# The last expert's down product by halves of the output columns

**Trace summary.** The page is one execution under the profiler, slowest core; times in us unless marked ns, Lnnn a source line. Parts: engine busy times, 40 slices in busy tenths (PEclk is TensorE's granted clock), DMA queues, the critical chain, the costliest instruction groups (busy, mean ns, idle before and its releaser), DMA issues.

```text
span 1836.4 us, 21251 instructions
## 1 busy us (share of the span) xinstructions
PE 1727.3 (94%) x8462; PEld 996.2 (54%) x8462; DVE 709.1 (39%) x1365; ACT 586.1 (32%) x1025; POOL 31.8 (2%) x58
## 2 busy tenths in 40 slices
PE   9998999999999999999999999898999889998898
PEld 8877788887878787787623222232232322232232
DVE  2584466603769999951222111121111211122112
ACT  1153122202356564650133322223222322223222
POOL 4000000000000000100000000000000000000000
PEclk9999999999999999999999999989999999899999
DMA  5330244442443443266779999999999999999996
GB/s 185 116 135 27 80 147 160 154 158 101 171 158 138 141 159 143 92 265 245 314 292 434 428 432 426 429 434 426 433 430 427 430 429 432 428 433 429 430 428 287
DMA packets 36015, 523.47 MB, mean 285 GB/s; under 512 B 3992, under 2 KB 4184, under 8 KB 5336
## 3 DMA queue, kind: packets, MB, share of 16 engines
q1 hardware_dynamic: 34704, 511.75, 68.1%
q10 hardware_dynamic: 1224, 10.50, 1.6%
HBM read 521.12 MB, written 1.12 MB: 284 GB/s over the span
## 4 chain that ended last, share of the span: by engine, by line
PE 48%; DMA 33%; DVE 13%; DVEq 3%; ACT 2%; issue 1%; ACTq 0%; SPq 0%
DMA arena<-in_experts 32%; PE psum L577 10%; PE psum L1172 8%; PE psum L1144 7%; PE psum L923 6%; PE psum L896 4%; DVE arena L2052 4%; PE psum L1005 3%; DVE arena L2040 2%; PE psum L1154 2%; DVEq L2054 1%; PE psum L661 1%; PE psum L640 1%; PE psum L876 1%; DMA arena<-in_panels 1%
## 5 line engine op out<-in xcount | busy, mean ns | idle before, releaser
L1172 PE MATMUL psum<-arena 128*34 128x512 f32 x2048 | 466.9, 608 | 54.4 <-DMA arena<-in_experts 32.2
L1172 PEld LDWEIGHTS psum<-arena 128*34 128x34 f32 x2048 | 135.9, 113 | 358.3 <-issue 319.6
L923 PE MATMUL psum<-arena 128*128 128x272 f32 x1344 | 315.6, 394 | 1.6 <-DVE arena L2260 1.6
L1679 DVE SCALAR_TENSOR_TENSOR arena<-psum,arena 34x512 f32<-34x512 f32 x64 | 44.2, 690 | 691.7 <-ACT arena L1242 691.7
L923 PEld LDWEIGHTS psum<-arena 128*128 128x128 f32 x1344 | 255.4, 191 | 57.1 <-DVE arena L2260 2.1
L1144 PE MATMUL psum<-arena 128*34 128x512 f32 x1024 | 251.2, 647 | 11.0 <-DMA arena<-in_experts 10.0
L577 PE MATMUL psum<-arena 128*128 128x256 f32 x992 | 215.4, 378 | 0.0
L577 PEld LDWEIGHTS psum<-arena 128*128 128x128 f32 x992 | 187.2, 189 | 27.6 <-issue 1.2
L1144 PEld LDWEIGHTS psum<-arena 128*34 128x34 f32 x1024 | 65.9, 120 | 184.1 <-issue 180.3
L1642 ACT ACTIVATE arena<-psum 34x512 f32<-34x512 f32 x64 | 38.0, 594 | 323.0 <-PE psum L1172 323.0
L2052 DVE SCALAR_TENSOR_TENSOR arena<-arena 128x272 f32<-128x272 f32 x240 | 112.1, 528 | 3.5
(11 more groups left out here) (425 smaller groups left out, 1434.5 us busy)
## 6 DMA issues: line engine op xcount, KB each, us to landing
arena<-in_experts SPq DMA_DIRECT2D x56, 4096.0 KB, 41.4
arena<-in_experts SPq DMA_DIRECT2D x80, 2048.0 KB, 41.7
arena<-in_panels SPq DMA_DIRECT2D x91, 1024.0 KB, 4.8
arena<-in_down_panels SPq DMA_DIRECT2D x8, 1408.0 KB, 6.2
arena<-scr ACTq DMA_DIRECT2D x4, 2176.0 KB, 9.4
out<-arena SPq DMA_DIRECT2D x4, 256.0 KB, 2.0
arena<-in_x_cols ACTq DMA_DIRECT2D x1, 548.0 KB, 5.2
arena<-in_x_cols SPq DMA_DIRECT2D x1, 544.0 KB, 4.7
```

The source lines that it names most:

```text
L923: ins = mm(pair[k][:, b, 0:T], slot8[k][:, c, b * P:(b + 1) * P], src[:, c, :], start=c == 0, stop=c == DC - 1)
L1172: ins = mm(psum[lo:lo + CAP, p % 2, :], xg[:, c, :], r_up[t % RING][:, c, :], start=c == 0, stop=c == DC - 1)
```

**Old kernel.**

| what | value |
|---|---|
| median of 3 runs | 1840.1 us (1838.98 to 1840.18) |
| span of the profiled execution, first to last instruction | 1836.4 us |
| what lies around the span, against the median | 3.7 us |
| TensorE busy | 1727.3 us (94%) |
| VectorE busy, ScalarE busy | 709.1 us (39%), 586.1 us (32%) |
| data moved | 523.47 MB, mean 285 GB/s, about 430 GB/s over the second half of the span |
| mean granted clock of TensorE | 0.968 of full speed |

**Reference program.**

```python
def expert_choice_ffn(xn, w_router, w_gate, w_up, w_down):
    cap = CAPACITY_FACTOR * T // N_EXPERTS                      # 34
    aff = jax.nn.softmax(jnp.einsum('btd,de->bte', xn, w_router), axis=-1)
    top_aff, top_idx = lax.top_k(jnp.swapaxes(aff, 1, 2), cap)
    xg = xn[bi, top_idx]
    hg = jnp.einsum('becd,edf->becf', xg, w_gate)
    hu = jnp.einsum('becd,edf->becf', xg, w_up)
    y = jnp.einsum('becf,efd->becd', jax.nn.silu(hg) * hu, w_down)
    ...  # y times top_aff, added to the picked tokens

def rms_norm_2(x, w):
    y = x * lax.rsqrt(jnp.mean(x * x, axis=-1, keepdims=True) + EPS)
    return y * w
```

**Modification.** Only the last expert and the end are touched. The down panels of expert 15 are laid out anew on the host: panels 188 and 189 hold all 2048 hidden rows (1024 each) of the left 512 output columns, panels 190 and 191 those of the right 512. In `last_down(half, part)` the eight products of a panel alternate between the two column halves of the array: even blocks of hidden rows add up in partitions 0 to 33, odd ones in partitions 64 to 97, of bank 2 (left) or bank 1 (right). The two sums are added by the scatter, which now contracts over 98 rows: `otT` is copied to partitions 0 to 33 as well, and the rows between are zeros, set with two memsets far ahead. TensorE's order at the end becomes: `last_down(0, 0)`, `turn_rows`, two products of one row that spread the gains over 128 partitions, `last_down(0, 1)`, `last_down(1, 0)`, the scatter of the left half, `last_down(1, 1)`, the scatter of the right half. Panel 191 comes in four transfers of 512 KB, with a wait for each ahead of the two products that need it.

The gains are loaded as one row of 4 KB, issued by ScalarE behind p = 1 of the last expert, and VectorE copies the spread gains from PSUM. Squares are taken for each column half, the left half's sum and its product with the gains ahead of the right half's; at the end VectorE multiplies the right half by inverse root and gains, and the left half by the inverse root alone. The right halves are stored first.

```diff
-        wfin, squared = ring[5][:, 0:D], ring[6][:, 0:D]
+        free = ring[(12 * (E - 1) + 1) % RING]
+        wfin, squared, gains = free[0:1, 0:D], free[:, D:2 * D].rearrange("p (a b) -> p a b", a=2), free[:, 2 * D:3 * D]
...
-                if together(t):
+                if t == 12 * E - 1:
+                    for j in range(4):
+                        loaded = ev(f"quarter{j}_loaded") if j < 3 else ring_loaded[t % RING]
+                        sp.dma_start(ring[t % RING][:, 1024 * j:1024 * j + 1024],
+                                     a["experts"][e, 5][:, 4096 + 1024 * j:5120 + 1024 * j]).then_inc(loaded, 16)
+                elif together(t):
...
-            sp.wait_ge(ring_done[5], (12 * E - 1) // RING)
-            sp.dma_start(wfin, a["w_norm_final_2"].rearrange("(a n) -> a n", a=1).to_broadcast([P, D])).then_inc(ev("wfin_loaded"), 16)
...
+            def last_down(half, part):
+
+                t = 12 * E - 4 + 2 * half + part
+                k = t % RING
+                for c in range(8):
+                    if t < 12 * E - 1 and c == 0:
+                        pe.wait_ge(ring_loaded[leader(t) % RING], 16 * arrivals(t))
+                    elif t == 12 * E - 1 and c == 6:
+                        pe.wait_ge(ring_loaded[k], 16 * arrivals(t))
+                    elif t == 12 * E - 1 and c % 2 == 0:
+                        pe.wait_ge(ev(f"quarter{c // 2}_loaded"), after[f"quarter{c // 2}_loaded"] + 16)
+                    f, lo = 8 * part + c, 64 * (c % 2)
+                    ins = mm(psum[lo:lo + CAP, 2 - half, :], hx[:, f, :], ring[k][:, 512 * c:512 * c + 512],
+                             start=f < 2, stop=f >= EB - 2)
+                if part:
+                    ins.then_inc(ev("halves_done"), 1)
+
+            def last_scatter(half):
+
+                pe.wait_ge(ev("ysb_ready"), after["ysb_ready"] + 2 * half + 2)
+                for tb in range(2):
+                    mm(psum[:, 4 + 2 * tb + half, :], otT[(E - 1) % 2][0:64 + CAP, tb * P:(tb + 1) * P],
+                       y_last[:, half * 512:half * 512 + 512], start=False, stop=True,
+                       skip_group_check=True).then_inc(ev("scattered"), 1)
+
+            def spread_gains(half):
+
+                mm(psum[:, 3 - 3 * half, :], one_col[0:1, 0:1].to_broadcast([1, P]), wfin[:, half * 512:half * 512 + 512],
+                   start=True, stop=True).then_inc(ev("wfin_spread"), 1)
...
                 if e:
                     pe.wait_ge(ev("ex_out"), after["ex_out"] + e)
+                if e + 1 == E:
+                    last_down(0, 0)
+                    pe.wait_ge(ev("h_ready"), after["h_ready"] + 4 * e + 4)
+                    turn_rows(psum[:, 0, :], 1)
+                    pe.wait_ge(ev("wfin_loaded"), after["wfin_loaded"] + 16)
+                    spread_gains(0)
+                    pe.wait_ge(ev("hx_copied"), 2 * e + 2)
+                    spread_gains(1)
+                    last_down(0, 1)
+                    last_down(1, 0)
+                    last_scatter(0)
+                    last_down(1, 1)
+                    last_scatter(1)
+                    return
                 down(e, 0)
...
+                        if e + 1 == E:
+                            A(otT[e % 2][0:CAP, :], psum[0:CAP, 3, 0:S], ACT.Copy)
                         A(otT[e % 2][64:64 + CAP, :], psum[0:CAP, 3, 0:S], ACT.Copy).then_inc(ev("ot_copied"), 1)
+                    if p == 1 and e + 1 == E:
+                        t = 12 * e + 1
+                        act.wait_ge(ring_done[t % RING], t // RING + 1)
+                        act.dma_start(wfin, a["w_norm_final_2"].rearrange("(a n) -> a n", a=1)).then_inc(ev("wfin_loaded"), 16)
...
+            last_rows(0)
             for tb in range(2):
-                act.wait_ge(ev("scattered"), after["scattered"] + tb + 1)
-                A(squared,
-                  psum[:, 4 + 2 * tb:6 + 2 * tb, :].rearrange("p a b -> p (a b)"), ACT.Square, accum_out=ss[:, 0, tb:tb + 1])
+                last_squares(0, tb).then_inc(ev("sums_left"), 1)
+            last_rows(1)
+            for tb in range(2):
+                act.wait_ge(ev("left_out"), after["left_out"] + tb + 1)
+                last_squares(1, tb)
                 act.drain()
-                A(ss[:, 0, tb:tb + 1], ss[:, 0, tb:tb + 1], ACT.Ln, scale=1.0 / D, bias=eps_t)
+                A(rst[:, tb:tb + 1], ss[:, 1, tb:tb + 1], ACT.Ln, bias=ss[:, 0, tb:tb + 1])
                 act.drain()
-                A(ss[:, 0, tb:tb + 1], ss[:, 0, tb:tb + 1], ACT.Exp, scale=-0.5).then_inc(ev("rfin_ready"), 1)
+                A(rst[:, tb:tb + 1], rst[:, tb:tb + 1], ACT.Exp, scale=-0.5).then_inc(ev("rfin_ready"), 1)
...
+            v.memset(xt[32:64, :], 0.0)
+            v.memset(otT[(E - 1) % 2][32:64, :], 0.0)
...
+            for half in range(2):
+                dve.wait_ge(ev("wfin_spread"), after["wfin_spread"] + half + 1)
+                CP(gains[:, half * 512:half * 512 + 512], psum[:, 3 - 3 * half, :])
+            dve.drain()
+            last_rows(0)
+            for tb in range(2):
+                dve.wait_ge(ev("sums_left"), after["sums_left"] + tb + 1)
+                TT(h_tok[:, tb, 0:512], psum[:, 4 + 2 * tb, :], gains[:, 0:512], MUL)
+                TS(ss[:, 0, tb:tb + 1], ss[:, 0, tb:tb + 1], EPS, None, ADD).then_inc(ev("left_out"), 1)
+            last_rows(1)
             for tb in range(2):
                 dve.wait_ge(ev("rfin_ready"), after["rfin_ready"] + tb + 1)
-                for half in range(2):
-                    STT(h_tok[:, tb, 512 * half:512 * half + 512], psum[:, 4 + 2 * tb + half, :], ss[:, 0, tb:tb + 1],
-                        wfin[:, 512 * half:512 * half + 512], MUL, MUL).then_inc(ev("out_ready"), 1)
+                STT(h_tok[:, tb, 512:1024], psum[:, 5 + 2 * tb, :], rst[:, tb:tb + 1], gains[:, 512:1024], MUL,
+                    MUL).then_inc(ev("out_ready"), 1)
+                TS(h_tok[:, tb, 0:512], h_tok[:, tb, 0:512], rst[:, tb:tb + 1], None, MUL).then_inc(ev("out_ready"), 1)
```

More of the change, by code:

```diff
@@ L467, in _ @@
                     expert_panel(e, q)
[L468 to L469 removed]
             for i in range(4):
[L471 removed]
+                tb, half = i // 2, 1 - i % 2
                 sp.wait_ge(ev("out_ready"), i + 1)
[L473 removed]
+                sp.dma_start(out[0][tb * P:(tb + 1) * P, 512 * half:512 * half + 512],
+                             h_tok[:, tb, 512 * half:512 * half + 512]).then_inc(ev("stored"), 16)
             sp.wait_ge(ev("stored"), 64)
@@ L1149, in scatter @@
                 pe.wait_ge(ev("ex_out"), after["ex_out"] + e + 1)
-                if e == E - 1:
-                    pe.wait_ge(ev("ex_half"), after["ex_half"] + 1)
                 for tb in range(2):
                     for half in range(2):
[L1154 to L1157, removed]
+                        mm(psum[:, 4 + 2 * tb + half, :], otT[e % 2][64:64 + CAP, tb * P:(tb + 1) * P],
+                           ysb[:, half * 512:(half + 1) * 512], start=False, stop=False, skip_group_check=True)
+            def last_down(half, part):
[22 more added lines that the diff above has]
+                   start=True, stop=True).then_inc(ev("wfin_spread"), 1)
             def expert(e):
@@ L1198, in expert @@
                 turn_rows(psum[:, 0, :], 1)
-                if e and e + 1 < E:
+                if e:
                     scatter(e - 1)
@@ L1205, in _ @@
                 expert(e)
-            scatter(E - 1)
         @block.scalar
@@ L1653, in _ @@
                 A(hx[:, 8:16, :].rearrange("p a b -> p (a b)"), psum[:, 0, 0:8 * CAP], ACT.Copy).then_inc(ev("hx_copied"), 1)
+                if e + 1 == E:
+                    break
                 t = 12 * e + 11
                 act.wait_ge(ring_done[t % RING], t // RING + 1)
-                for half in range(2 if e + 1 < E else 1):
+                for half in range(2):
                     A(ysb[:, half * 512:(half + 1) * 512], psum[64 * half:64 * half + CAP, 2, :], ACT.Copy)
@@ L2359, in _, with last_rows @@
                     scaled_tokens(e + 1)
-            dve.wait_ge(ring_done[(12 * E - 1) % RING], (12 * E - 1) // RING + 1)
-            CP(ysb[:, 512:1024], psum[64:64 + CAP, 2, :]).then_inc(ev("ex_half"), 1)
-            dve.wait_ge(ev("wfin_loaded"), after["wfin_loaded"] + 16)
+            def last_rows(half):
+                dve.wait_ge(ev("halves_done"), after["halves_done"] + half + 1)
+                CP(y_last[64:64 + CAP, 512 * half:512 * half + 512], psum[64:64 + CAP, 2 - half, :]).then_inc(ev("ysb_ready"), 1)
+            for half in range(2):
+                dve.wait_ge(ev("wfin_spread"), after["wfin_spread"] + half + 1)
[7 more added lines that the diff above has]
+            last_rows(1)
             for tb in range(2):
                 dve.wait_ge(ev("rfin_ready"), after["rfin_ready"] + tb + 1)
-                for half in range(2):
```

(7 more changed lines are left out.)

14 lines of the change are left out of this document (12 added, 2 removed).

**After the run.** Run time stayed within half a per cent, up by 0.34%.

The changed kernel takes 1846.97 us (median of 7 runs, 1842.29 to 1847.97) against 1840.04 us of the kernel before on the same chip: the ratio is 1.0034, with a 95% interval of 1.0023 to 1.0044. It is slower by about 6 us, clear of the 0.2% that can be told from no change; the forecast was 1845.0 us, and the median lies just under the top of the stated range, 1847.0.

The account below looks back on a forecast made before the run. It took one late panel, 191, and 11.0 us of work behind it to bound the end. Span 1836.4 + 2.2 (+4.5 - 2.3) + 2.8 for the clock = 1841.4, with 3.7 around it 1845.1, said 1845.0; range 1841.5 to 1847.0.

Parts of the forecast that it names:

- What bounds the end, and the order's cost: Last four panels: late panel 191 and 11.0 us behind it; TensorE's new order ends the last product 4.5 us later.
- the quarters: Panel 191's four transfers with four waits: hide nothing, cost and gain both nothing, as TensorE arrives after they land.
- The full-clock part of the sum: End of the kernel without a clock fall: +4.5 ahead of the last product, -2.3 behind it, +2.2 us.
- Behind the last product: Last product to end of span: 8.7 us against 11.0, 2.3 us gained.
- The clock: TensorE's granted clock falls to half around the second turning, costing 2.8 us; chance of the fall 0.72.
- bounds of 1.64 and 3.35: Cheap and dear price in us of a clock fall, read from scatter to down product in experts 14 and 11.
- longer and emptier: Reason given for the fall: 4.8 us without dense products around the second turning, 2.3 of them idle.
- one sign: Sign of being right: last down product some 4.5 to 8 us later than 1825.4, measured from the start of p = 3.
- The gains on ScalarE's queue: Gains' load lands within the 21.8 us available and costs nothing; rival of late gains, about 1863 us, chance 0.04.
- The rival on the other side: Panel 191 lands later: break-even from 21.8 us behind panel 187, 3.7 us faster from about 25.5; chance 0.04.
- The clock that stays: Rival: TensorE keeps full clock through the last panels, +2.2 us, 1842.3 us; chance 0.16.
- The remark that the kernel before hid such a fall: Before, the end hid a clock fall behind TensorE's wait for panel 191; after, nothing hides it.

Follow-up runs that it names:

- x1: The changed kernel with the last expert's panels used as left 0, right 0, left 1, right 1, two ahead of the second turning; 1.0014 of the kernel before.
- x2: The changed kernel with the gains spread by the transfer on SP's queue again, without one-row products and their copies; 1.0016 of the kernel before.
- x7: The changed kernel with both scatters behind the last down product and the squares behind them; 1.0022 of the kernel before.
- x8: The changed kernel with panel 191 in one transfer and one wait; 1.0031 of the kernel before.
- x3: The changed kernel with four unused products ahead of the SiLU wait and the second spread product behind panel 189; 1.0021 of the kernel before.
- x9: x2 with five unused products added in the idle time ahead of the second turning; 1.0007 of the kernel before.

**Why the prediction was right, and where it was not.**

**What bounds the end, and the order's cost: right.** The idle time was 2.22 us (2.3 worked out), no down panel waited for a transfer, and the quarters hid nothing. At full clock the one-row products take 0.95 us each (x1) where the 34-row rows gave 0.90, and two products of 98 rows 1.92 where I put 1.80. The full-clock part of the sum, +2.2 us of which +4.5 lie ahead of the last product, is borne out by x1 and x2, which differ from the change by single parts and land within 0.2 us (x1) and 0.9 us (x2) of the same arithmetic. Of these 0.9 us, 0.65 are the wait for ScalarE's copy, which the one-row products had covered and which I had not counted for x2.

How little room there was, the waits of the kernel before from 1800 us on show directly; TensorE stood 0.8 us for panel 191 (us in total, times, longest):

```profile
PE psum L1144 <- DMA arena<-in_experts: 0.8, 1, 0.8
```

**Behind the last product: right in the sum, with two misses that cancel.** 8.6 us against 8.7 worked out and 11.0 before. But the second token half's multiply came 4.6 us behind the last product, where I had 5.05, and from the end of the last multiply to the end of the span it took 2.9 us, where I had kept the 2.48 of before. The squares, the multiply of the right half and that of the left half (compare and the earlier trace rows):

```profile
1839.01 0.60 ACT L1719 ACTIVATE arena<-psum 128x512 f32<-128x512 f32 x1 [1.38 <-PE psum L1184]
...
1840.37 0.75 DVE L2450 SCALAR_TENSOR_TENSOR arena<-psum,arena 128x512 f32<-128x512 f32 x1 [2.63 <-ACT arena L1737]
...
1841.58 0.75 DVE L2450 SCALAR_TENSOR_TENSOR arena<-psum,arena 128x512 f32<-128x512 f32 x1
...
1842.25 0.48 DVE L2452 TENSOR_SCALAR arena<-arena 128x512 f32<-128x512 f32 x1
```

**The clock: the fall was right, its price too small.** I took 2.8 us between bounds of 1.64 and 3.35 from experts 14 and 11. In this execution the turning took 0.64 us more than at full clock, the one-row products 1.8 and the two panels 2.5: 4.9 us, above the upper bound. x7's execution shows 5.0, x8's 3.4, x3's 1.8. So the step that failed is the size of this term. The loss is about half of the time spent at half clock, and that time was 3.4 us in expert 14 and in x3, 6.8 in expert 11 and in x8, and 10.2 in the change and in x7: the rows that I chose hold the first two lengths and not the third. They differ in what stood behind the fall. In experts 14 and 11 it came 3.2 and 2.4 us into the scatter, with dense panels to follow; in the change it came ahead of the turning, with the two one-row products still to come. That this made it last longer is argued from these few executions, not shown. Nor do the runs bear out the reason that I gave for the fall, a stretch "longer and emptier": x2 kept full clock through 3.8 us, and x3 lost it behind 2.3. What sets off a fall stays open.

With 4.9 for 2.8 the sum gives +7.1 us, and from the start of p = 3 it was +7.1 (41.4 against 34.3). For the same reason one sign was missed: measured from the start of p = 3, the last down product came 9.5 us later, not 4.5 to 8. Of panels 189 and 190 only the first saw half clock. That the median still lies in the range, just under its top, is in part luck: the seven runs lie between 1842.3 and 1848.0, there is a trace of only one, and how often each length came is not known.

**The gains on ScalarE's queue: right.** They were there within 23 us, with SP's panels taking 36 to 45 us from issue to landing at that time. The gains' row was issued 9.7 us behind the start of the issue of panel 191's last quarter (1785.49) and used 5.6 us ahead of that quarter's landing (1823.8), so it did not stand behind the other queue's transfers. The Trainium skill (DMA: Bandwidth & Descriptors, Queues, rings and completion order) has the engines take turns between queue rows, and this order of landing agrees with it; when the row landed, the trace does not say.

**The rival on the other side** (a late panel 191) did not come: the last quarter landed at 19.6 us, like the whole panel. The agreement of three runs within 1.2 us, which I held against it, was a small sample: the runs of the kernel before made beside the experiments lie between 1836.8 and 1845.8 us. **The clock that stays** was seen in the traces of x1, x2 and x9, not in that of the change. The remark that the kernel before hid such a fall behind its wait for panel 191 holds for at most 0.8 us, the length of that wait (above), and in its trace no fall came between p = 3 and that wait.

**What to carry to other kernels.**

When the last transfer is what the end waits for, first measure how long the engine that uses it stands waiting. Here it was 0.8 us, so all of the work that was moved ahead of that panel, and of the waits that lost their cover, was paid except for these 0.8 us. A layout by output halves must keep its independent parts together (both first parts, then both second parts), or it moves the dependency up. And where the granted clock may fall, price the fall by how long half clock can last: here it lasted 3.4, 6.8 or 10.2 us and cost half of that, so two rows with the shorter lengths gave a bound that was too low.

**What the runs showed of the hardware.**

- Products of one row cost about what products of 34 rows do: 0.95 us each at full grant (x1) against 0.90, and 1.85 at half (the change).
- 10.2 us at half clock began at the end of 2.2 us of idle time and went on through a turning, two one-row products and most of a panel, with TensorE busy in nearly all of it. In x2, 2.5 us of idle time were followed by no fall.
- The fourth of four short transfers held SP's queue for 6.4 us at its issue (1785.49), where the first took 0.33. It cost nothing here, as no later panel was to be issued; its cause was not tried.
- The stream thins out at its end: 317 GB/s over 1816 to 1818, 207 over 1818 to 1822, 36 over 1822 to 1826, while the first quarter landed at 1820.1 and the last at 1823.8. The kernel before, with panel 191 whole, shows the same (279, 240, 135 and 18 GB/s in steps of 2 us from 1816 on), so the four transfers are not its cause.
